# Down projection of one feed-forward block as three fp32r products, with the state layer's buffers and angles rearranged

**Trace summary.** One profiled execution on the slowest core, in us unless ns is written; L12 is line 12 of the kernel. 1 busy time (PEld: TensorE's weight loads), 2 busy tenths in 40 slices (PEclk: granted clock), 3 DMA queues, 4 the chain that ended last, 5 costly groups with the idle time before them and its releaser, 6 DMA issues.

```text
span 2767.1 us, 40366 instructions
## 1 busy us (share of the span) xinstructions
PE 2484.2 (90%) x16619; PEld 1709.4 (62%) x16619; DVE 1244.5 (45%) x1867; ACT 788.6 (29%) x1119; POOL 208.3 (8%) x247
## 2 busy tenths in 40 slices
PE   7997999997887887879999999989989998787998
PEld 2854679853443443436767767759746965553996
DVE  3205555425110010005756746666335625895664
ACT  2101444310000000004545535543403410001553
POOL 0403100000000000000000000000000041451000
PEclk9998999998999999999999999989999999989999
DMA  8727185576999999998757747765547544603452
GB/s 297 164 87 250 31 266 182 184 304 252 365 394 395 394 395 394 394 396 287 255 182 244 259 162 261 263 212 183 185 180 253 180 162 151 237 38 122 154 179 86
DMA packets 287830, 648.72 MB, mean 234 GB/s; under 512 B 12623, under 2 KB 102896, under 8 KB 274296
## 3 DMA queue, kind: packets, MB, share of 16 engines
q10 hardware_dynamic: 151440, 358.68, 35.7%
q1 hardware_dynamic: 130648, 275.51, 28.5%
q0 software_dynamic: 5584, 12.28, 2.4%
HBM read 645.38 MB, written 1.05 MB: 234 GB/s over the span
## 4 chain that ended last, share of the span: by engine, by line
PE 71%; DMA 14%; DVE 8%; ACTq 3%; issue 3%; ACT 1%; POOL 0%; SPq 0%; DVEq 0%
DMA ring<-in_moe_w 12%; PE bank L1477 7%; PE bank L1419 6%; PE bank L641 5%; PE bank L1437 5%; PE bank L1438 5%; PE bank L1436 5%; PE bank L643 4%; PE bank L642 4%; PE bank L656 3%; ACTq L509 3%; PE bank L1444 2%; PE bank L1445 2%; PE bank L1443 2%; DVE H L2146 2%
## 5 line engine op out<-in xcount | busy, mean ns | idle before, releaser
L994 DVE TENSOR_TENSOR w_low<-ring,w_high 128x1024 fp32r<-128x1024 f32 x252 | 305.2, 1223 | 127.6 <-ACT w_high L799 125.3
L799 ACT ACTIVATE w_high<-ring 128x1024 fp32r<-128x1024 f32 x252 | 265.3, 1059 | 195.1 <-PE bank L643 193.5
L1436 PE MATMUL bank<-ht_low,up_high 128*128 128x256 f32 x960 | 272.9, 284 | 0.0
L2245 DVE TENSOR_TENSOR ring_low<-ring,up_high 128x1024 fp32r<-128x1024 f32 x164 | 190.5, 1220 | 82.9 <-ACT up_high L1930 82.4
L978 DVE TENSOR_TENSOR HT<-HT,bank 128x256 f32<-128x256 f32 x35 | 14.7, 421 | 443.2 <-PE bank L615 425.8
L1477 PE MATMUL bank<-ring,arena 128*128 128x512 f32 x432 | 189.1, 599 | 0.7 <-ACT arena L1154 0.7
L1437 PE MATMUL bank<-ht_high_cf_up,up_high 128*128 128x256 f32 x640 | 183.0, 286 | 0.0
L1436 PEld LDWEIGHTS bank<-ht_low,up_high 128*128 128x128 f32 x960 | 180.3, 188 | 1.6 <-DVE arena L2146 1.5
L1438 PE MATMUL bank<-ht_high_cf_up,ring_low 128*128 128x256 f32 x640 | 181.1, 283 | 0.0
L1930 ACT ACTIVATE up_high<-ring 128x1024 fp32r<-128x1024 f32 x164 | 161.5, 1046 | 56.2 <-PE bank L1445 43.7
L615 PE MATMUL bank<-ring,arena 128*64 128x256 f32 x1120 | 135.8, 385 | 44.1 <-DMA ring<-in_moe_w 44.0
(11 more groups left out here) (396 smaller groups left out, 4361.0 us busy)
## 6 DMA issues: line engine op xcount, KB each, us to landing
ring<-in_moe_w ACTq DMA_DIRECT2D x340, 1024.0 KB, 13.8
ring<-in_w_ada SPq DMA_DIRECT2D x48, 1024.0 KB, 7.3
ring<-in_ada_w SPq DMA_DIRECT2D x48, 1024.0 KB, 4.9
ring<-in_ffn_w_up SPq DMA_DIRECT2D x44, 1024.0 KB, 5.1
ring<-in_ffn_w SPq DMA_DIRECT2D x33, 1024.0 KB, 5.3
ring<-in_ret_w_in SPq DMA_DIRECT2D x24, 1024.0 KB, 5.1
ring<-in_ffn_w_down SPq DMA_DIRECT2D x22, 1024.0 KB, 4.9
ring<-in_w_in SPq DMA_DIRECT2D x12, 1024.0 KB, 10.1
```

The lines of the kernel that those rows point to most:

```text
L799: act.activation(WH[half % SPLIT][:, :], slot(moe_first + i)[:, HALF * (half % 2):HALF * (half % 2) + HALF], ACT.Copy)\
L994: dve.tensor_tensor(out=WL[half % SPLIT][:, :], in0=slot(i)[:, HALF * (half % 2):HALF * (half % 2) + HALF], in1=WH[half % SPLIT][:, :], op ...
L1436: pe.matmul(o, high, HT_LOW[:, k, :], start=k == 0, stop=False)
```

**Old kernel.**

| what | value |
|---|---|
| time, median of 3 runs | 2769.68 us (2769.48 to 2770.57) |
| the profiled execution's own time | 2768.86 us |
| its span in the trace | 2767.1 us |
| TensorE matmul busy | 2484.2 us, 90% of the span |
| VectorE busy | 1244.5 us, 45% |
| ScalarE busy | 788.6 us, 29% |
| GpSimd busy | 208.3 us, 8% |
| chain that ended last | TensorE 71%, DMA 14%, VectorE 8% |

**Computes.**

```python
def conv_ffn(h, w_up, conv_w, conv_b, w_down):          # 1024 -> 2 x 2816 -> 1024, run once per layer
    val, gate = jnp.split(h @ w_up, 2, axis=-1)
    gate = lax.conv_general_dilated(gate, conv_w, ...) + conv_b   # 3 taps along the tokens
    return (jax.nn.silu(gate) * val) @ w_down

def s5_mixer(h, w_in, lam_re, lam_im, log_dt, ...):
    dt = jnp.exp(log_dt)[:, None]
    mag = jnp.exp(lr * dt)
    ar = mag * jnp.cos(li * dt)
    ai = mag * jnp.sin(li * dt)
    ...                                                 # a linear recurrence over the tokens
    ya, yb = jnp.split(y @ w_glu, 2, axis=-1)
    return ya * jax.nn.sigmoid(yb)

for i in range(2):
    ...
    x = x + g1 * (retention_mixer if i == 0 else s5_mixer)(...)
    x = x + g2 * conv_ffn(...)
```

**Change tried.** The down projection of "cf0" is split like the other two: ScalarE and VectorE split the hidden values during the up projection and the down tiles after it, and TensorE runs three products. For the tiles from the third on it has a ring of four halves for the high parts in place of eight, since the state layer's cosine table takes the room of the other four. The state layer's arrays move to other places. The angles are computed in three pieces between the conversions of the tiles; the exponential of `log_dt` comes ahead of the block, and the other exponential and the sines come between two tiles.

```diff
-        SPLIT_DOWN = {"ffn_up": "ffn_down", "cf_up1": "cf_down1"}
+        SPLIT_DOWN = {"ffn_up": "ffn_down", "cf_up0": "cf_down0", "cf_up1": "cf_down1"}
...
-            return ring_of[n % len(ring_of)][:, :]
+            return ring_of[n % 4 if part == "cf_up0" and n >= UP_HALVES else n % len(ring_of)][:, :]
...
-        SBR, SBI = at(2048, KD, 2, P), at(4096, KD, 2, P)
-        CFR, CFI, NCFR = at(6144, S5_TILES, 32), at(7168, S5_TILES, 32), at(20480, S5_TILES, 32)
-        TC, TS = at(8192, S5_TILES, P), at(12288, S5_TILES, P)
-        EA = at(11840, 4, 9, S5_TILES)
+        SBR, SBI = at(2048, KD, 2, P), at(9728, KD, 2, P)
+        CFR, CFI, NCFR = at(4096, S5_TILES, 32), at(11776, S5_TILES, 32), at(12800, S5_TILES, 32)
+        TC, TS = at(18432, S5_TILES, P), at(5632, S5_TILES, P)
+        EA = H[:, :, :].rearrange("p t n -> p (t n)")[:, 0:36 * S5_TILES].rearrange("p (a b c) -> p a b c", a=4, b=9)
...
-        def s5_angles(dve, tt, ts, to_period):
+        def s5_angles(step, dve, tt, ts, to_period):
             dt, th, lrdt, t0 = (SP[:, i, :] for i in (0, 1, 2, 10))
 
-            dve.wait_ge(sem("s5_dt"), 1)
-            tt(th, lam_im, dt, ALU.mult)
-            tt(lrdt, lam_re, dt, ALU.mult)
-
-            to_period(EA[:, 0, 0, :], th, t0, 0, None)
-            for k in range(1, 9):
-                ts(EA[:, 0, k, :], EA[:, 0, 0, :], float(2 ** k), None, ALU.mult)
-            to_period(EA[:, 2], EA[:, 0], EA[:, 1], 0, None)
-            to_period(EA[:, 3], EA[:, 0], EA[:, 1], 1, sem("s5_arg"))
+            if step == 0:
+                dve.wait_ge(sem("s5_dt"), 1)
+                tt(th, lam_im, dt, ALU.mult)
+                tt(lrdt, lam_re, dt, ALU.mult, sem("s5_arg"))
+
+                to_period(EA[:, 0, 0, :], th, t0, 0, None)
+                for k in range(1, 9):
+                    ts(EA[:, 0, k, :], EA[:, 0, 0, :], float(2 ** k), None, ALU.mult)
+            elif step == 1:
+                to_period(EA[:, 2], EA[:, 0], EA[:, 1], 0, sem("s5_arg"))
+            elif step == 2:
+                to_period(EA[:, 3], EA[:, 0], EA[:, 1], 1, sem("s5_arg"))
...
# TensorE, gated_ffn
-                if up in SPLIT_DOWN:
-                    split_rows_out(st, up, SPLIT_HID[up])
-                else:
-                    rows_out(st, down, lambda k: HID[:, k, :], FF // 256,
-                             lambda j: pe.wait_ge(sem("hid_taken"), hid_base + j + 1))
+                split_rows_out(st, up, hid_base)
...
# ScalarE, gated_ffn
+                def room(d):
+
+                    return 4 if up == "cf_up0" and d >= 2 else 8
...
-                    if j and up in SPLIT_DOWN:
+                    if j:
                         hidden_high(j - 1)
...
-                if up in SPLIT_DOWN:
-                    hidden_high(FF // 256 - 1)
-                    for d in range(2, FF // 256):
-                        weights_high(st, up, down_halves(d), 8)
+                hidden_high(FF // 256 - 1)
+                for d in range(2, FF // 256):
+                    if beside:
+                        beside(d - 2)
+                    weights_high(st, up, down_halves(d), room(d))
...
-            gated_ffn(sbm, "cf_up0", HID_CF[0], 0, (3, 0))
+
+            def s5_trig(step):
+                if step == 2:
+                    act.wait_ge(sem("s5_arg"), 1)
+                    ch.step(act.activation(SP[:, 3, :], SP[:, 2, :], ACT.Exp), sem("s5_trig"))
+                elif step == 3:
+                    act.wait_ge(sem("s5_arg"), 2)
+                    ch.step(act.activation(EK[:, 1], EA[:, 2], ACT.Sin), sem("s5_trig"))
+                    act.wait_ge(sem("s5_arg"), 3)
+                    ch.step(act.activation(EK[:, 0], EA[:, 3], ACT.Sin), sem("s5_trig"))
 
             ch.step(act.activation(SP[:, 0, :], log_dt, ACT.Exp), sem("s5_dt"))
-            act.wait_ge(sem("s5_arg"), 1)
-            ch.step(act.activation(SP[:, 3, :], SP[:, 2, :], ACT.Exp), sem("s5_trig"))
-            ch.step(act.activation(EK[:, 1], EA[:, 2], ACT.Sin), sem("s5_trig"))
-            ch.step(act.activation(EK[:, 0], EA[:, 3], ACT.Sin), sem("s5_trig"))
+            gated_ffn(sbm, "cf_up0", HID_CF[0], 0, (3, 0), s5_trig)
+
             norm_stats(X, 6, 4)
...
# VectorE, gated_ffn
-                if up in SPLIT_DOWN:
-                    hidden_low(FF // 256 - 1)
-                    for d in range(2, FF // 256):
-                        weights_low(st, up, down_halves(d))
+                hidden_low(FF // 256 - 1)
+                for d in range(2, FF // 256):
+                    if beside:
+                        beside(d - 2)
+                    weights_low(st, up, down_halves(d))
...
-            gated_ffn(sbm, "cf_up0", HID_CF[0], 0, (3, 0))
+            gated_ffn(sbm, "cf_up0", HID_CF[0], 0, (3, 0), lambda step: s5_angles(step, dve, tt, ts, to_period))
             mod_here((3, 0))
-            s5_angles(dve, tt, ts, to_period)
-            add_to_x(4, sbm, sbm.first["cf_down0"] + FF // 256 - 1, ada_part(5), XT)
+            add_to_x(4, sbm, sbm.first["cf_down0"] + FF // 256 - 1, ada_part(5), XT_CF0)
```

More of the change, by code:

```diff
@@ L317, in build @@
         eps = small[:, 124:125]
-        HID = at(0, FF_CHUNKS, SEQ)
         SIL = [at(5632 + 512 * i, 2, SEQ) for i in range(2)]
@@ L422, in build @@
         SPLIT_PARTS = ["ffn_up", "ret_qk", "cf_up0", "cf_up1"]
-        SPLIT_DOWN = {"ffn_up": "ffn_down", "cf_up1": "cf_down1"}
-        SPLIT_HID = {"ffn_up": 0, "cf_up1": FF // 256}
+        SPLIT_DOWN = {"ffn_up": "ffn_down", "cf_up0": "cf_down0", "cf_up1": "cf_down1"}
         TURN_OF = {"ffn_up": "ffn", "ret_qk": "ret", "cf_up0": "cf0", "cf_up1": "cf1"}
@@ L428, in build @@
         SPLIT_BASE = {"ffn_up": 0, "ret_qk": UP_HALVES + DOWN_HALVES, "cf_up0": UP_HALVES + DOWN_HALVES + RET_HALVES,
-                      "cf_up1": 2 * UP_HALVES + DOWN_HALVES + RET_HALVES}
+                      "cf_up1": 2 * (UP_HALVES + DOWN_HALVES) + RET_HALVES}
         UP_HIGH = [parts(f"up_high{i}", arena_at, 14336 + HALF * i, HALF) for i in range(8)]
@@ L1067, in build @@
         UT = at(0, KD, SEQ)
-        SBR, SBI = at(2048, KD, 2, P), at(4096, KD, 2, P)
-        CFR, CFI, NCFR = at(6144, S5_TILES, 32), at(7168, S5_TILES, 32), at(20480, S5_TILES, 32)
-        TC, TS = at(8192, S5_TILES, P), at(12288, S5_TILES, P)
-        EA = at(11840, 4, 9, S5_TILES)
-        CTMP = [at(16384 + 1024 * i, S5_TILES, 32) for i in range(2)]
-        TTMP = [at(18432 + 1024 * i, S5_TILES // 2, 64) for i in range(2)]
+        SBR, SBI = at(2048, KD, 2, P), at(9728, KD, 2, P)
+        CFR, CFI, NCFR = at(4096, S5_TILES, 32), at(11776, S5_TILES, 32), at(12800, S5_TILES, 32)
+        TC, TS = at(18432, S5_TILES, P), at(5632, S5_TILES, P)
+        EA = H[:, :, :].rearrange("p t n -> p (t n)")[:, 0:36 * S5_TILES].rearrange("p (a b c) -> p a b c", a=4, b=9)
+        CTMP = [at(13824 + 1024 * i, S5_TILES, 32) for i in range(2)]
+        TTMP = [at(15872 + 1024 * i, S5_TILES // 2, 64) for i in range(2)]
+        XT_CF0 = at(9728, BANK)
         def in_modr(off, *shape):
@@ L1087, in build @@
         SU = spare[:, D + BANK:D + BANK + P]
-        SW = [at(16384 + 512 * i, 2, SEQ) for i in range(4)]
-        SQ = [[at(18432 + 1024 * i + 512 * j, 2, SEQ) for j in range(2)] for i in range(2)]
+        SW = [at(13824 + 512 * i, 2, SEQ) for i in range(4)]
+        SQ = [[at(15872 + 1024 * i + 512 * j, 2, SEQ) for j in range(2)] for i in range(2)]
         S5_PAIRS = S5_TILES // 2
@@ L1103, in build @@
         S5Y = HT
-        GLS = at(20480, BANK)
-        GLT = at(20992, BANK)
+        GLS = at(5120, BANK)
+        GLT = at(17920, BANK)
         def b2_pool(pool, ch, gain, mod_bias):
@@ L1930, in weights_high, with gated_ffn @@
                     act.activation(high_of(part, n), slot(base + tile)[:, HALF * q:HALF * q + HALF], ACT.Copy).then_inc(sem("up_high"), 1)
-            def gated_ffn(st, up, hid_base, conv=None, spread=None):
+            def gated_ffn(st, up, hid_base, conv=None, spread=None, beside=None):
+                def room(d):
+                    return 4 if up == "cf_up0" and d >= 2 else 8
                 def hidden_high(j):
@@ L1945, in gated_ffn @@
                         weights_high(st, up, up_halves(j + 1), 8)
-                    elif up in SPLIT_DOWN:
+                    else:
                         for d in range(2):
-                            weights_high(st, up, down_halves(d), 8)
+                            weights_high(st, up, down_halves(d), room(d))
                     if j == 2 and spread:
@@ L1952, in gated_ffn @@
                     if j >= 2:
-                        if up in SPLIT_DOWN:
-                            act.wait_ge(sem("hid_ready"), SPLIT_HID[up] + j - 1)
-                        else:
-                            act.wait_ge(sem("hid_taken"), hid_base + j - 1)
+                        act.wait_ge(sem("hid_ready"), hid_base + j - 1)
                     if conv is None:
@@ L2246, in weights_low, with gated_ffn @@
```

(10 more changed lines are left out.)

**Predicted.** TensorE was taken to set the pace around the change. 2769.7 us less 17.3 saved, plus 0.3 for splitting and 1.0 for contention, gave 2753.7 us; predicted 2753.5 us, range 2750.5 to 2759.

**After the run.** About level: a run takes 0.25% less time than it did.

The changed kernel takes 2763.71 us (median of 9 runs, 2759.22 to 2765.44), against 2769.65 us (2766.92 to 2773.25) for the kernel before. The ratio is 0.9975, with a 95% interval of 0.9965 to 0.9986: 6.9 us faster, and between 3.9 and 9.7 us (the two medians by themselves are 5.9 us apart). The forecast of 2753.5 us (2750.5 to 2759) had the right sign and was 10.2 us too low. The profiled execution took 2759.22 us (span 2757.4 us), 9.64 us less than the profiled one of before, so more of the gain is seen in the traces than in the medians.

The account below looks back on a forecast made before the run.

Parts of the forecast that it names:

- TensorE bounds the stage: In the cf0 down projection, TensorE sets the pace, busy 75.41 of 75.50 us; VectorE is busy only 12.10 us, ScalarE 4.28 us.
- The saving of 17.3 us: The cf0 down projection as three fp32r products takes the second block's 58.20 us in place of 75.50 us.
- Splitting the hidden values during the up projection costs 0.3 us: In the cf0 up projection, splitting hidden values loses 0 to 0.5 us; the second block takes 106.50 against 106.00 us.
- Contention with GpSimd costs 1 us: In the cf0 down projection, GpSimd's table building slows VectorE's conversion of the tiles; 1 us lost as likely.
- upper bound of 4 us: Doubled VectorE halves make a cf0 down tile's conversion 5.9 us, 0.6 us too long, for about six tiles.
- Nothing behind the stage changes: Behind the cf0 down projection, nothing waits: tables start some 7 us later but end before the shorter projection does.

**Why the prediction was right in sign and too low.**

**Main cause of the outcome.** The down projection of the feed-forward block ahead of the state layer ("cf0") is bound by TensorE. As three fp32r products per float32 product it took 61.45 us undisturbed and 63.35 us as the change runs it, in place of 75.70 us. Such a shortening reaches the next layer in full: with 14 of its 88 float32 products left out of the kernel before, worth 12.0 us, the state layer's first product came 12.02 us earlier. The changed kernel brings it 11.75 us earlier, and the end of the trace 9.2 us earlier, measured from the first product of the up projection. That 9.2 us lies inside the interval of both timed comparisons (3.9 to 9.7 us, and 6.7 to 14.7 us in a later one, from the ratio 0.9961, 0.9947 to 0.9976, of 2771 us).

**TensorE bounds the stage: right.** It was busy for 75.7 of 75.7 us before and waits once, for 1.3 us, after.

**The saving of 17.3 us: mis-sized, 14.25 us.** This is the first step that failed, a term of the sum that was 3 us too large. The length was taken from the same stage of the last feed-forward block ("cf1"), which already has three products, and was read as 58.20 us. That window ended where VectorE starts on the first half of the tokens, with 12 of 264 products still to come. From first product to last it is 61.45 us in the kernel before, and the same 61.45 us in "cf0" once nothing disturbs it: 75.70 - 61.45 = 14.25 us.

**Splitting the hidden values during the up projection costs 0.3 us: it cost nothing.** From the first product of the up projection to the first of the down projection both kernels took 131.35 us.

**Contention with GpSimd costs 1 us: right mechanism, 2.4 us.** VectorE's halves of 1.22 us grew to 2.9 us beside GpSimd's 128x1024 products, and TensorE waited. With the table products left out, the halves stayed at 1.22 us and the state layer began 2.4 us earlier: 1.9 us of that on TensorE, 0.5 us in VectorE's first addition to the stream, which met a table product too (1.18 us for 0.69 us). The forecast's upper bound of 4 us held, but partly by luck: it took a half beside GpSimd as doubled, from VectorE products of 128x256 in the state layer of 882 against 426 ns. The 882 ns are a mean of two kinds: of the 32 products 18 were undisturbed and took 0.41 us, and 14 lay beside a GpSimd product and took 1.48 to 1.50 us, over three times as long. So a tile beside the 128x1024 products needed 1.05 + 2 x 2.9 = 6.9 us and not 5.9 us, but only the last two tiles met them; beside the smaller products in front the pairs of halves took 2.6 to 4.2 us, for 2.4 us undisturbed. The tables also ran later than forecast: they ended at 2301.3 us, just ahead of TensorE's last product (2302.7 us), partly because GpSimd was slowed as well (39.9 us in place of 28.3 us).

**Nothing behind the stage changes: 2.8 us were lost there in these traces.** This is the second step that failed. The forecast said that nothing behind the stage waits, as the tables end before it does; they did, but its sum put all that lies behind at nothing, and TensorE's clock behind the stage was not in it. In the state layer and its output products the changed kernel took 237.1 us against 234.3 us, with the same work. 1.56 us of it is the last run of output products (64 TensorE instructions), 29.31 us at a granted clock of 0.95 in place of 27.75 us at 1.00. The other 1.2 us lie at one place in the recurrence, where TensorE came back to 2.4 GHz 130.1 us after the state layer's first product in place of 124.4 us, and VectorE waited 3.8 us for its products in place of 0.6 us. Neither the new layout (run alone, with the angles' buffer elsewhere: instruction lengths as before, 234.8 us) nor the conversion is needed for it, since the kernel before with 7, 14 or 21 products left out lost 2.4 to 3.2 us there as well. What takes the time is TensorE's clock, which fell to its lower level (1.2 GHz) while TensorE stood idle between the layers, and again after its waits between the recurrence's steps. Why it comes back later in the changed kernel is open. Both traces of the changed kernel show the loss (237.1 and 237.2 us), and neither trace with the float32 projection in full does; but a shorter stage does not always bring it, since the changed kernel without table products, 14.1 us shorter in front, took 234.8 us. The Trainium skill, page "TensorE: Matmul & The Clock Gate", section "HAM oscillation — how this bites in real kernels", describes the same pattern, a clock that falls when the engine waits and leaves the next work to start at half rate; the traces agree, with 0.95 against 1.00 in a run of products that has no idle time of its own and stands behind waits of 1.6, 1.8 and 0.8 us.

**The rest.** The traces show 9.2 us, the medians of the first comparison 5.9 us and those of the later one 9.5 us; the differences are taken as scatter, and where it arises is for the most part open. The time at which the same unchanged code reaches the up projection was 2108.0 to 2116.3 us in eight traces, and the second execution of the changed kernel that was profiled took 7.6 us longer than the first with 0.16 us of it behind that point. The two executions of the first comparison that were profiled reached it at 2108.4 and 2108.0 us, the earliest of the eight; the one before lies 0.8 us below its kernel's median and the changed one 4.5 us below.

Summed: 14.25 us saved, 2.4 us lost to GpSimd, 0.1 us in the ends of the additions, 2.8 us lost to the clock, 0.3 us gained in the last block: 9.25 us, where 9.2 us were measured. From 2769.65 us that gives 2760.4 us, already above the range; the other 3.3 us up to the measured 2763.71 us are put down to that scatter. The range of 2750.5 to 2759 us was too narrow at its upper end: it allowed for contention but for neither a mis-read window nor a scatter of 7 us.

**What to carry to other kernels.**

When a stage's length is taken over from a twin stage, count its instructions: x252 where 264 belong says that the window is cut. A conversion on VectorE with two SBUF inputs should not run beside GpSimd products that read SBUF, or must have room for one whole instruction of GpSimd in front of each of its own. A mean over like instructions can hide two kinds: before a ratio of two means is used as a factor, look at the single ones. And a gain ahead of a stretch in which TensorE idles now and then may arrive only within a few microseconds of its size (here within 0.5 to 3.2 us): cut the traces at common points on both sides of such a stretch before giving a difference a cause.

**What was not expected of the hardware.**

- A float32 product of 128x512 takes 0.86 us (75.70 us / 88), the three fp32r products in its place 0.70 us (61.45 us / 88), 0.233 us each: the gain of the split form is 19% of TensorE's time, and it needs 2.27 us of ScalarE's and VectorE's per 128x1024 half.
- GpSimd and VectorE delay each other by nearly a whole instruction: 1.22 to 2.9 us and 1.9 to 2.9 us. GpSimd filling a buffer, which reads nothing, did not delay a pair of VectorE products (2.36 us).
- The same stretch, the state layer and its output products, took 234.3 to 237.5 us in eight traces, in the order of where TensorE's clock was back at its upper level. Its mean does not tell: in the recurrence two of the three shorter traces had a granted clock of 0.86, the five longer ones 0.88 to 0.89.
